# One logarithm and one exponential for the four feed-forward norms of the next group, with their scalings, turns and copies in the last gate steps

## What was changed

The squares stay in steps 4, 8, 12 and 16 but sum into one tile for the whole group; one logarithm and one exponential over four columns stand in step 16. The scalings of the four blocks move from steps 5, 9, 13, 17 to 17, 18, 19, 20; the turns from 6, 10, 14, 18 to 18, 19, 20, 21; the copies from 7, 11, 15, 19 to 19, 20, 21 and behind the last step. The first group's own blocks, ahead of the gate steps, stay as they were.

```diff
+        fs4 = SB(top, "fs4", [128, 3, 4], F32)
...
# TensorE, behind the matmuls of step j
-                    if grp < 3 and j in (6, 10, 14, 18):
-                        pe_normT(pe, grp * 4 + 4 + (j - 6) // 4)
+                    if grp < 3 and j >= 18:
+                        pe_normT(pe, grp * 4 + 4 + j - 18)
...
# ScalarE, behind the Silu of step j
                     if grp < 3 and j in (4, 8, 12, 16):
-                        act_norm(act, grp * 4 + 4 + (j - 4) // 4)
-                    if grp < 3 and j in (7, 11, 15, 19):
-                        act_h2T(act, grp * 4 + 4 + (j - 7) // 4)
+                        blk = grp * 4 + 4 + (j - 4) // 4
+                        act.wait_ge(*x1_ok.at(blk, 1))
+                        act.activation(fsq[:], x1[blk // 4 % 2][:, blk % 4, :], AF.Square, accum_out=fs4[:, 0, blk % 4:blk % 4 + 1]).then_inc(*f_rstd.up(("sq", blk)))
+                    if grp < 3 and j == 16:
+                        act.wait_ge(*f_rstd.at("sq", grp * 4 + 7))
+                        if grp:
+                            act.wait_ge(*f_xn.at(grp * 4 + 3))
+                        act.activation(fs4[:, 1, :], fs4[:, 0, :], AF.Ln, bias=EPS, scale=1.0 / DM).then_inc(*f_rstd.up(("ln4", grp)))
+                        act.wait_ge(*f_rstd.at("ln4", grp))
+                        act.activation(fs4[:, 2, :], fs4[:, 1, :], AF.Exp, scale=-0.5).then_inc(*f_rstd.up(*[("rs", grp * 4 + 4 + b) for b in range(4)]))
+                    if grp < 3 and j >= 19:
+                        act_h2T(act, grp * 4 + 4 + j - 19)
+                if grp < 3:
+                    act_h2T(act, grp * 4 + 7)
...
# VectorE, scaling
-            dve.tensor_scalar(fxn[i][:], x1[blk // 4 % 2][:, blk % 4, :], fss[i][:, 2:3], None, ALU.mult).then_inc(*f_xn.up(blk))
+            rs = fss[i][:, 2:3] if blk < 4 else fs4[:, 2, blk % 4:blk % 4 + 1]
+            dve.tensor_scalar(fxn[i][:], x1[blk // 4 % 2][:, blk % 4, :], rs, None, ALU.mult).then_inc(*f_xn.up(blk))
...
# VectorE, behind the product (and, in the first group, the wfo row) of step j
-                    if grp < 3 and j in (5, 9, 13, 17):
-                        dve_xn(dve, grp * 4 + 4 + (j - 5) // 4)
-                    if grp < 3 and j in (7, 11, 15, 19):
-                        dve_h2T(dve, grp * 4 + 4 + (j - 7) // 4)
+                    if grp < 3 and j >= 17 and j < 21:
+                        dve_xn(dve, grp * 4 + 4 + j - 17)
+                    if grp < 3 and j >= 19:
+                        dve_h2T(dve, grp * 4 + 4 + j - 19)
+                if grp < 3:
+                    dve_h2T(dve, grp * 4 + 7)
```

## The program it belongs to

```python
def rms_norm(x, g):
    xf = x.astype(jnp.float32)
    y = xf * lax.rsqrt(jnp.mean(xf * xf, axis=-1, keepdims=True) + NORM_EPS)
    return (y * g.astype(jnp.float32)).astype(x.dtype)

def modulate(h, shift, scale):
    return h * (1.0 + scale) + shift

def swiglu(h, w_in, w_out):
    gate, up = jnp.split(h @ w_in, 2, axis=-1)
    return (jax.nn.silu(gate) * up) @ w_out
...
        x = x + g1 * (y[:, CTX_LEN:] @ w_out[layer])
        x = x + g2 * swiglu(modulate(rms_norm(x, norm_ffn_g[layer]), sh2, sc2),
                            w_ffn_in[layer], w_ffn_out[layer])
...
    return rms_norm(x, final_g)
```

## Baseline

| | |
|---|---|
| time, median of 3 | 1833.98 us (1832.44 to 1834.65) |
| time of the profiled execution | 1833.23 us |
| its span, slowest core (core 1) | 1831.5 us |
| spans of the 8 cores | 1808.9 to 1831.5 us |
| busy, whole span | PE 87%, DVE 55%, ACT 48% |
| TensorE waits from 1290 to 1700 us | 6.9 us for `fxn` (2 times), 6.7 for `wst` from memory (2), 1.8 for `x` (1), 1.7 for `yT` (1) |
| ScalarE table loads from 1250 us on | 32 of 1283 ns |

### Its profile

The page is one execution under the profiler, slowest core; times in us unless marked ns, Lnnn a source line. Parts: engine busy times, 40 slices in busy tenths (PEclk is TensorE's granted clock), DMA queues, the critical chain, the costliest instruction groups (busy, mean ns, idle before and its releaser), DMA issues. The chain is left out here.

```text
span 1831.5 us, 35648 instructions; the slowest of 8 cores (1808.9 to 1831.5 us)
## 1 busy us (share of the span) xinstructions
PE 1599.1 (87%) x14174; PEld 1007.7 (55%) x14174; DVE 1008.2 (55%) x2653; ACT 885.9 (48%) x2265; POOL 558.0 (30%) x766
## 2 busy tenths in 40 slices
PE   6448999999999999899966977972798999999998
PEld 1445567667766776556745866861343444444443
DVE  0442367887798779766763585584454232232212
ACT  1853466777677667654463382372342243243211
POOL 0011243354425333322225675672011011011110
PEclk9568999999999999999977997995899999999999
DMA  9650100100100000223405101006899599598691
GB/s 282 224 126 1 18 2 8 13 8 2 12 9 8 2 8 2 70 93 102 131 1 74 24 1 24 1 1 175 169 207 203 125 118 119 123 123 111 98 121 47
DMA packets 156628, 136.66 MB, mean 75 GB/s; under 512 B 22320, under 2 KB 139824, under 8 KB 156464
## 3 DMA queue, kind: packets, MB, share of 16 engines
q0 software_dynamic: 118816, 55.68, 25.4%
q1 hardware_dynamic: 37648, 78.70, 12.9%
HBM read 181.65 MB, written 8.39 MB: 104 GB/s over the span
## 5 line engine op out<-in xcount | busy, mean ns | idle before, releaser
L137 DVE CAST_PREDICATED yT<-lm,bank 128x256 bf16<-128x256 uint8 (+1 forms) x728 | 281.1, 408 | 125.5 <-PE bank L106 121.7
L106 PE MATMUL bank<-yT,wst 128*128 128x512 bf16 x1408 | 316.3, 386 | 8.8 <-DMA wst<-w_fi 7.1
L106 PEld LDWEIGHTS bank<-yT,wst 128*128 128x128 bf16 x1408 | 138.9, 99 | 179.7 <-issue 27.4
L115 ACT CAST Xs<-bank 128x256 bf16<-128x256 f32 x624 | 206.3, 377 | 46.0 <-PE bank L106 43.0
L146 POOL DMA_DIRECT2D wst<-w_fi x88 | 77.8, 889 | 439.8 <-PE bank L106 437.7
L106 PE MATMUL bank<-hT,wqk 128*128 128x512 bf16 (+2 forms) x736 | 203.8, 368 | 1.2 <-ACT Lrow L115 1.2
L121 DVE TENSOR_TENSOR aT<-bank,sg 128x512 bf16<-128x512 f32 x88 | 60.8, 691 | 227.6 <-PE bank L106 195.6
L106 PEld LDWEIGHTS bank<-yT,Xs 128*128 128x128 bf16 x1248 | 103.3, 97 | 134.3 <-ACT Xs L115 86.1
L106 PE MATMUL bank<-yT,Xs 128*128 128x64 bf16 x1248 | 155.9, 196 | 19.8 <-ACT Xs L115 16.8
L106 PE MATMUL bank<-yT,Mn 128*128 128x128 bf16 x1248 | 157.9, 223 | 8.9 <-DVE yT L137 1.7
L112 ACT ACTIVATE sg<-bank 128x512 bf16<-128x512 f32 x88 | 52.5, 597 | 229.9 <-PE bank L106 229.7
(11 more groups left out here) (243 smaller groups left out, 3360.0 us busy)
## 6 DMA issues: line engine op xcount, KB each, us to landing
wst<-w_fi POOLq DMA_DIRECT2D x88, 512.0 KB, 9.4
xt<-xs SPq DMA_DIRECT2D x34, 512.0 KB, 6.3
ob<-w_fo SPq DMA_DIRECT2D x22, 512.0 KB, 8.1
kT<-ada_w SPq DMA_DIRECT2D x8, 1024.0 KB, 5.1
vtok<-ada_w SPq DMA_DIRECT2D x8, 1024.0 KB, 5.2
x<-xo SPq DMA_DIRECT2D x16, 512.0 KB, 9.7
out<-ob SPq DMA_DIRECT2D x16, 512.0 KB, 2.7
adw<-ada_w SPq DMA_DIRECT2D x2, 2048.0 KB, 13.5
```

Of the source, the lines that this page charges most:

```text
L106: return self.carry(self.real.matmul(out, lhsT, rhs, start=start, stop=stop)) if self.real else Nothing()
L115: return self.carry(self.real.copy(out, in_)) if self.real else Nothing()
L137: return self.carry(self.real.copy_predicated(out, mask, data)) if self.real else Nothing()
```

## A guess before measuring

The prediction took TensorE to bound the gate steps; waits for copies of 8.0 + 8.0 + 10 = 26 us plus 3 for the clock gave 1834 + 29 = 1863 us. It predicted 1862 us, 8 times in 10 between 1850 and 1872.

## Timing with the edit

Slower: a run takes 1.9% more time than it did.

The changed kernel takes 1868.59 us (median of 4, 1865.68 to 1869.58) against 1833.85 us (median of 4, 1832.44 to 1834.65): 34.7 us more, ratio 1.0188 with a 95% interval of 1.017 to 1.0205. It is slower. Every ratio given here leaves out executions in which the cores of one die show a lower clock than those of the other. The profiled execution of before has a span of 1831.5 us, that of after one of 1868.0 us.

What follows compares the result with a forecast made beforehand.

Steps and rivals of the forecast that it cites:

- fewer table loads are worth nothing: ScalarE loses up to 18 table loads, about 23 us with the logarithms and exponentials; TensorE waits for none, so no gain.
- the turns wait for product, scaling and copies: Steps 19 and 20: TensorE stands still 3.0 us each, signals included; step 21, without scaling, 2.0; 8.0 us a group.
- The term too large: VectorE's scaling ahead of the copies in steps 19 and 20, put at 1.06 us.
- the wfo row and the wait for its weights: First group: a 1.22 us row plus about 0.5 for weights adds 1.7 us in each of three steps.
- a term 2 too large: First group's waiting ahead of the turns, wfo row and its weights included: 13.1 us.
- a return of 3: First group: perhaps 3 of the 13.1 us come back, since TensorE waits there for memory anyway.
- The clock falls behind the pauses: Pauses lower the granted clock in the groups with turns: 1 us a group, 3 us in all.
- ScalarE's copies end earlier and don't matter: ScalarE's copies end earlier than VectorE's because its Silu needs only the gate half; no time added.
- The sum, 29 us: Waits of 8.0, 8.0 and 10 us make 26, plus 3 for the clock; 1834 + 29 = 1863 us.
- The term of the first: First group's loss: 10 us of waiting and 1 us of clock, 11 us.
- that of the third: Third group's loss: 8.0 us of waiting and 1 us of clock, 9 us.
- that of the second: Second group's loss: 8.0 us of waiting and 1 us of clock, 9 us.

## Review

### Why the prediction was right

The change made the kernel 34.7 us slower, 1868.6 instead of 1833.9 us. The main cause is that TensorE stood still in front of the next block's turns until VectorE had copied the block before out of the same banks: 24.5 us in nine places, none of which existed before. A lower clock behind some of these waits adds about 5 us, and 0.2 us of lost overlap at each wait adds 1.8; together that is the 31.5 us by which the three groups of blocks with such turns grew. With VectorE's copy moved ahead of that step's product, and nothing else changed, the ratio to the kernel before fell from 1.0188 to 1.0037; with ScalarE's copy moved ahead of its Silu too, the kernel took the time of before (ratio 0.9998, 0.9981 to 1.0015).

The forecast was 1862 us, with a range of 1850 to 1872 and slower as nearly certain. The mechanism was foreseen; several terms of the sum were not right, and errors of both signs cancelled. Point by point:

- *TensorE bounds the gate steps and waits for no norm, so fewer table loads are worth nothing.* Right. Table loads went from 32 to 14 in the feed-forward part, 1.283 us each. With the late places kept and the batching undone they came back, and the kernel took 1.019 times the time of before, against 1.0188 with the batching. The Trainium skill ("ScalarE: Activation LUTs", What ACT_TABLE_LOAD costs) gives about 1283 ns for a load, which is what the trace shows. For every switch the same section adds about 1380 ns of drain; that the trace does not bear out, as ScalarE is idle only 0.6 us in all in front of the 32 loads before. The Trainium skill also says ("Perfetto Trace Analysis", Identifying Performance Opportunities) that improving a kernel generally means improving its most-contended engine. The windows agree: in the second group ScalarE's work fell from 43.5 to 34.8 us of some 130, while TensorE, full before, got nothing from it.
- *In steps 19 and 20 the turns wait for product, scaling and copies, 3.0 us each; in step 21 for product and copies, 2.0 us; 8.0 us a group.* The mechanism was right and the size nearly so. In the third group the waits were 2.46, 2.46 and 1.79 us, and with the restarts the group grew by 7.25 us. The term too large was the scaling: the 1.06 us were read from the kernel before, but the scalings on this path took 0.74, and 0.66 from their start to the copy's. Why the same operation was longer before is not shown.
- *In the first group the wfo row and the wait for its weights add 1.7 us in each of three steps, 13.1 us in all, of which 3 come back.* The waits were 4.59, 3.59 and 2.93 us, 11.1 in all, 2 less than forecast: 1.3 of that as in the third group, and the wait for the row's weights stood in the way in one of the three steps (0.9 us), not in each. But nothing came back: TensorE's waits for its own weights from memory were 6.7 us on the slowest core after and 7.1 before, and 7.3 and 7.8 on the mean of the 8 cores. (The kernel with both engines' copies ahead had 9.5 there, so against that one the pauses took up some 2 us.) TensorE stood idle 11.2 us more in this group where the sum had 10. That is close by luck: a term 2 too large and a return of 3 that failed to come.
- *The clock falls behind the pauses, 1 us a group, 3 us in all.* Under-sized in the first two groups, absent in the third. The same matmuls kept TensorE busy 4.2 us longer in the first group and 2.1 in the second; less the 0.6 us that the third group, at full clock, loses in overlap at its three waits, the clock took about 5 us (3.6 and 1.5) where 3 were forecast. Read directly, the matmuls behind the three waits of the first group took 1.7, 1.7 and 1.4 us more than at full pace, 4.8 in all; in the kernel before, other stretches of this group ran at the lower clock. For the first group this term was mis-sized most: 3.6 instead of 1, most of the way from the 11 us of the sum to the 15.4 measured.
- *ScalarE's copies end earlier and don't matter.* Right as long as VectorE's are late; once VectorE's were moved ahead, ScalarE's ended last and held the turns up by 0.4 us in eight places.
- *The sum, 29 us: 11, 9 and 9 by group.* The three groups grew by 31.5 us (15.4, 8.9, 7.3). The term of the first was 4.4 too small, that of the third 1.7 too large, and that of the second was met with 6.7 us of waiting instead of 8 and more of the clock. That the total came out within 2.5 us is in part luck. The sum gave 1863 us; the forecast of 1862 gives no reason for the one less.

Between the groups' 31.5 us and the 34.7 us between the medians, 3 us aren't traced to the change. The interval of the ratio, 31.2 to 37.6 us, holds both. In the profiled execution the gate steps also began 4.7 us later, and in the profiled execution of the kernel with both engines' copies moved ahead 5.1 us later; that execution was 4.7 us longer than the one of before, while the kernel as a whole took the time of before. What moves that start by 5 us from one execution to the next, and whether the change has a part in it, stays open.

### What to carry to other kernels

When a consumer must empty a buffer before its producer may go on, the place of the emptying in the consumer's own program decides. Put it ahead of any operation that waits for what the producer has just been given to do; here one call behind instead of ahead of a product cost 24.5 us of waiting; moved ahead, 3.2 us were left, and they were for the other engine's copy. Spreading such hand-overs over many steps hides a bad order (one block every four steps, the same order cost nothing), packing them into consecutive steps exposes it. And work taken off an engine that the bound engine never waits for buys no time: here 23 us of table loads, worth nothing that could be measured.

### What the runs showed of the hardware that was not expected

A wait costs more than its length when the clock falls behind it, and the two were not in proportion. In the kernel with VectorE's copy directly behind the product, nine waits of 1.79 us on the slowest core were followed each time by matmuls at full pace (16 in 3.62 us). On the other seven cores it was so for 61 of 63; behind the turns of the remaining two TensorE also waited for memory, 3.54 and 1.02 us, and then took 5.51 and 5.30 us for the 16. In the changed kernel waits of 2.46 us were followed by the lower clock once in four on the slowest core: in the second group

```profile
1556.80 1.03 PE L109 MATMUL bank<-idb,fxn 128*128 128x128 bf16 x8 [2.46 <-DVE yT L128]
1557.62 4.87 PE L106 MATMUL bank<-yT,wst 128*128 128x512 bf16 x16
...
1564.95 0.62 PE L109 MATMUL bank<-idb,fxn 128*128 128x128 bf16 x8 [2.46 <-DVE yT L128]
1565.41 3.62 PE L106 MATMUL bank<-yT,wst 128*128 128x512 bf16 x16
```

the first pair took 1.66 us more than the second (1.03 + 4.87 against 0.62 + 3.62 at full pace, with the same wait ahead of it). On the 8 cores together it was 9 of 32: on seven cores the first such wait of the second group, on the eighth the two of the third. The waits of 4.59, 3.59 and 2.93 us in the first group all had it, and so had one of 2.09 us for a scaling just ahead of them; in the kernel with the batching undone, which has nearly the same waits, 3.87 us had it, but 3.59 and 2.93 had not, and of four waits of 2.45 or 2.46 us again one. A wait's length alone doesn't tell whether the clock falls; what else decides is not shown. The kernel in which the nine waits were shortened from 24.5 to 16.1 us also had 6.8 us less of TensorE's busy time, most of which is clock; some 1.7 us of it stood behind the wait of 2.09 us, which that execution did not have.
